# Token mixer of a hybrid block: attention scores between the two halves of the output product, and the softmax ahead of the residual's second addition

## The chip, the core and the metric

The kernel runs on one core of a Trainium2 chip. The core has a matrix engine (TensorE, "PE" in the rows, with its weight loads as "PEld"), a vector engine (VectorE, "DVE"), an engine for activation functions (ScalarE, "ACT"), a general engine (GpSimd, "POOL"), and SyncE ("SP"), which here does nothing but issue DMAs. Each runs its own instructions in order; semaphores order them against one another. The metric is the device time of one execution in microseconds. The kernel before was run three times: 1713.45, 1718.0 and 1719.99, median 1718.0.

## The reference

One layer over 2048 tokens of width 1024, all in float32:

```python
h = x + token_mixer(rms_norm(x, norm1_w), ...)       # 1
h = h + hier_moe(rms_norm(h, norm2_w), ...)          # 2: 32 experts, top 2 inside the best group
y = rms_norm(h, final_norm_w)

# token_mixer: one projection z = u @ w_in + b_in, its columns dealt out to two head groups
log_a = log_sigmoid(lr_a @ gla_w_a2 + gla_b_a2) / 16
o_a = gla_chunked(q_a, k_a, v_a, log_a)              # 4 heads, chunks of 64, running state
o_a = rms_norm_per_head(o_a) * silu(g_a)
s = q_b @ k_b.T * d**-0.5 - slope * |i - j|          # 8 heads, window of two chunks
p = softmax(concat([s, sink]))[..., :-1]
o_b = p @ v_b
return concat([o_a, o_b]) @ w_out
```

The change lies wholly in the token mixer, in the order in which its work is issued.

## The kernel before

The mixer works on 16 tiles of 128 tokens (`NT` = 16) in a software pipeline. `pipeline` calls, for each engine, one step function (`pe_iter`, `act_iter`, `dve_iter`, `pool_iter`, `sp_iter`) for i = 0 to 17. Steps 2 to 13 come from a hardware loop of two steps a turn; the others are written out. Inside a step the order of the work on each engine is the order of the code: no scheduler moves anything. Step i projects tile i and computes its scores, finishes attention, gating and output product of tile i - 1, and routes tile i - 2. A "general" step is one with new and old work, 1 to 14 here; `closing` is step 15 and `last` step 16, and both have an order of their own.

The names that the steps of the argument touch, in the order of a general step:

- On PE (`pe_iter`): projection `qk` (L366), the intra-chunk products `att` (L461), the state update `dS` (L472, needs `ke`), projection `v` (L358), the router (L424), projection `g` (L358), the products of linear attention (L502 to L510), of the window attention `ob` (L521, L530, need `pT`), projections `kv` and `qb`, the output product in two column halves, `wo(0)` and `wo(1)` (L389), and `scores` (L408).
- On DVE (`dve_iter`): softmax weights of tile i - 1 (L812 to L828), `turn_h` (L784, turns the residual for the router), the causal copy `attm` (L858), the turn of `pT` (L890), ... then `weigh_keys` (L958 to L965, ends with the weighted keys `keT`), `choose` in two halves of nine steps each (L729 to L751, routing of tile i - 2; none in step 1), `add_h` twice (L796, residual plus output product, one half each), `gates` (L977), `softmax` (L985 to L997: scores plus bias, maximum, its negative), and last `turn_keys` (L972), which writes `ke`.
- On ACT (`act_iter`): the decays (L676 to L680), `square_h` (L605, sum of squares of the residual, after both additions), `sigmoid` (L690), the eight exponentials (L701, L702).
- On POOL (`pool_iter`): the reciprocal root for that sum (`rstd_h`, L1034 and L1036), then the gate product `gm` (L1064, L1066).
- On SP (`sp_iter`), in this order at the end of a step: four stores of `keT` to DRAM, the store of the residual tile (`h_dram<-h_sb`, L294, waits for both additions by `h_ready`), the load of the regrouped keys (`decays_keys_gates<-ke_dram`, L297), and four loads of the residual in quarters (`u2T<-h_dram`, L302, wait for the store of the residual). `turn_keys` waits for the load of L297 by `ke_moved`; `dS` of the next step waits for `turn_keys` by `ke_ready`.

After the mixer come some 40 us of routing arithmetic and then the experts, which use none of the changed code. PE's banks (PSUM) go round by a table, `JOBS`; a job waits until the engine that read the bank's former content is done with it: `v` for the second `add_h` of the step before, `g` for `attm`.

Of the kernel before, what the change touches and what calls it, by code (L numbers as in the profile page):

```python
# [26 lines left out]
NT = SEQ // P  # L27
KD = D // P
CHUNK = 64
EPS = 1e-6  # L30
HA, DK, DV, LOWRANK = 4, 64, 128, 16
# [88 lines left out]
def mixer(nc, sem, bank, A, C, scratch, ctx):  # L120
# [219 lines left out]
    def pe_iter(pe, i, par):  # L340
        bk = {name: bank[k % 8] for k, (name, _, _) in enumerate(JOBS)}

        def on(name):
            k = INDEX[name]
            if not runs(k, i):
                return False
            for s, n in bank_free(k, i):
                wait(pe, s, n)
            return True
# [25 lines left out]
        def wo(n, chunks):  # L375

            if chunks[0] == HA:
                if not on(f"wo{n}"):
                    return
                if isinstance(i, int) and i == 1 and n == 0:  # L380
                    wait(pe, sem("w_out_loaded"), W_OUT)
                    wait(pe, sem("late_consts"), LATE)
                wait(pe, sem("ob_taken"), 2 * i)
            elif not runs(INDEX["wo0"], i):
                return
            for k in chunks:
                if k == 0:
                    wait(pe, sem("mixAT_taken"), i)
                m = pe.matmul(bk[f"wo{n}"][:, :], mixT[:, k, :], w_out[:, k, n * 512:(n + 1) * 512],  # L389
                              start=k == HA, stop=k == HA - 1)  # L390
            if k == HA - 1:
                m.then_inc(sem("wo_done"), 1)
# [7 lines left out]
        def scores():  # L400
            for gg in range(2):
                if on(f"s{2 * gg}") and on(f"s{2 * gg + 1}"):
                    wait(pe, sem("qbT_ready"), i + 1)
                    wait(pe, sem("kb_ready"), i + 1)
                    for m_ in range(2):
                        for a in range(2):
                            r = slice(64 * a, 64 * a + 64)
                            m = pe.matmul(bk[f"s{2 * gg + a}"][:, m_ * WK:(m_ + 1) * WK], qbT[r, 2 * gg + m_, :], kb[r, gg, :],  # L408
                                          start=True, stop=True)
                            if m_ == 1:  # L410
                                m.then_inc(sem("s_done"), 1)
# [20 lines left out]
        last, closing = isinstance(i, int) and i == NT, isinstance(i, int) and i == NT - 1  # L432
# [129 lines left out]
        if closing:  # L562
            wo(0, range(HA, KD))
            scores()
            wo(0, range(HA))
            wo(1, (*range(HA, KD), *range(HA)))
        elif last:
            wo(0, range(HA))
            router_sum(bank[5])
            wo(1, range(HA))  # L570
        else:
            for n in range(2):
                wo(n, (*range(HA, KD), *range(HA)))
            scores()
        if closing:
            keys(i)

# [3 lines left out]
    def act_iter(act, i, par):  # L581
        old = not isinstance(i, int) or 1 <= i <= NT
        new = not isinstance(i, int) or i < NT
# [16 lines left out]
        def square_h(t, half):  # L600
            wait(act, sem("h_ready"), 2 * t + 2)
            wait(act, sem("ssg_ready"), 2 * i)
            if last:
                wait(act, sem("ss2_ready"), t)
            act.activation(junk[:, :], h[:, half, :], ACT.Square, accum_out=ss[:, 8:9]).then_inc(sem("ss2_ready"), 1)  # L605

        closing, last = isinstance(i, int) and i == NT - 1, isinstance(i, int) and i == NT
# [75 lines left out]
            wait(act, sem("dS_done"), 2 * i)  # L683
            act.activation(ke[:, :], BK["keT"][:, 0:QKA], ACT.Copy).then_inc(sem("ke_ready"), 1)

        if old and not closing:
            square_h(i - 1, 1 - par)
        def sigmoid():
            wait(act, sem("lsg_ready"), i + 1)
            act.activation(g_t[:, :], g_t[:, :], ACT.Exp).then_inc(sem("sig_ready"), 1)  # L690
# [2 lines left out]
        if new:  # L693
            if not opening:
                sigmoid()
            if opening:
                copy_keys()

            wait(act, sem("nm_ready"), i + 1)
            for hh in range(HB):  # L700
                act.activation(sc[:, hh, :], sc[:, hh, :], ACT.Exp, bias=nm[:, hh:hh + 1], accum_out=sums[:, hh:hh + 1])  # L701
            act.activation(esink, esink, ACT.Exp).then_inc(sem("exps_ready"), 1)  # L702
            if closing:
                copy_keys()
            if opening:
                sigmoid()
# [46 lines left out]
    def dve_iter(v_, i, par):  # L753
        old = not isinstance(i, int) or 1 <= i <= NT
        new = not isinstance(i, int) or i < NT
# [37 lines left out]
        def add_h(t, n, half):  # L793
            wait(v_, sem("wo_done"), 2 * t + n + 1)
            hs = h[:, half, n * 512:(n + 1) * 512]
            dve.tensor_tensor(hs, BK[f"wo{n}"][:, :], hs, ALU.add).then_inc(sem("h_ready"), 1)  # L796

        closing, last = isinstance(i, int) and i == NT - 1, isinstance(i, int) and i == NT
# [176 lines left out]
        def gates():  # L975
            wait(v_, sem("g_ln"), i + 1)
            dve.scalar_tensor_tensor(g_t[:, :], g[:, :], 0.0, g_t[:, :], ALU.min, ALU.subtract).then_inc(sem("lsg_ready"), 1)  # L977
# [21 lines left out]
        if closing:  # L999
            softmax()  # L1000
            gates()
            weigh_keys()
            wait(v_, sem("xr_loaded"), 16 * i)
            add_h(i - 1, 0, 1 - par)
        elif isinstance(i, int) and i == 0:
            softmax()
            weigh_keys()
            gates()
        else:
            if new:  # L1010
                weigh_keys()
            if old:
                wait(v_, sem("xr_loaded"), 16 * i)
                for n in range(2):
                    if old2 and not (last and n == 1):
                        if n == 0:
                            v_.wait_ge(sem("logits_ready"), i - 1)
                        choose(v_, i - 2, n)
                    add_h(i - 1, n, 1 - par)
            if new:  # L1020
                gates()
                softmax()
                turn_keys()


    def pool_iter(po, i, par):

        old = not isinstance(i, int) or 1 <= i <= NT
        new = not isinstance(i, int) or i < NT
        pool = nc.gpsimd  # L1030

        def rstd(ready, done, n_ready, n_step, src, dst, width, count, *also):
            wait_apart(po, rider, (sem(ready), n_ready), *also)
            pool.tensor_scalar(src, src, 1.0 / count, EPS, ALU.mult, ALU.add).then_inc(sem("mean_steps"), 1)  # L1034
            wait(po, sem("mean_steps"), n_step)
            pool.tensor_tensor(dst, src, neghalf[:, 0:width], ALU.pow).then_inc(sem(done), 1)  # L1036

        late = {NT - 1: 0, NT: -2}.get(i, 1) if isinstance(i, int) else 1

        def rstd_x(t, x_step):  # L1040
            rstd("ss1_ready", "rstd1_ready", t + 1, x_step, ss[:, 0:1], ss[:, 1:2], 1, D,
                 (sem("diag_ready"), t))

        def rstd_h(n, h_step):
            rstd("ss2_ready", "rstd2_ready", n, h_step, ss[:, 8:9], ss[:, 9:10], 1, D,
                 (sem("v2_ready"), n - 1), (sem("logits_ready"), n - 1))

        if isinstance(i, int) and i == 0:
            rstd_x(0, 1)
        if not isinstance(i, int) or i + 1 < NT:  # L1050
            rstd_x(i + 1, 2 if isinstance(i, int) and i == 0 else 3 * i)
        if old:
            rstd("ssg_ready", "rstdg_ready", 2 * i, 3 * i + late, ss[:, 4:8], ss[:, 12:16], HA, DV,
                 (sem("mixA_ready"), i - 1))
            if isinstance(i, int) and i == NT:
                rstd_h(i - 1, 3 * i - 1)
            if not (isinstance(i, int) and i == NT - 1):
                rstd_h(i, 3 * i if isinstance(i, int) and i == NT else 3 * i + late + 1)
        if new:
            if isinstance(i, int) and i == 0:  # L1060
                wait(po, sem("late_consts"), LATE)
            wait(po, sem("mixA_ready"), i)
            wait(po, sem("sig_ready"), i + 1)
            pool.tensor_tensor(gm[:, :], g[:, :], g_t[:, :], ALU.mult).then_inc(sem("gm_step"), 1)  # L1064
            po.wait_ge(sem("gm_step"), i + 1)
            pool.tensor_tensor(gm[:, :].rearrange("p (a b) -> p a b", a=HA), gm[:, :].rearrange("p (a b) -> p a b", a=HA),  # L1066
                               gnorm[:, None, :].to_broadcast([P, HA, DV]), ALU.mult).then_inc(sem("gm_ready"), 1)

    return loads, act_loads, sp_iter, pe_warm, pe_iter, act_iter, dve_iter, pool_iter


# [904 lines left out]
```

## Time and profile before

| | |
|---|---|
| profiled execution, its own time | 1719.35 us |
| its span | 1717.5 us |
| PE busy | 1667.0 us (97%) |
| DVE busy | 746.9 us (43%) |
| ACT busy | 476.6 us (28%) |
| POOL busy | 526.0 us (31%) |
| mean granted clock of TensorE | 0.991 of full speed |

Mixer: from the start to about 894 us; routing to about 932 us; experts to the end. One general step takes 54.1 us. A row of the timeline gives the start of an instruction or of a run of equal ones, how long it lasts, its engine and source line, and in brackets for how long the engine was idle before it and what ended that. Busy time on PE is modelled for the end of each matmul.

### The profile page before, as it was taken

The numbers are of one execution on the slowest core, as the hardware profiler recorded it, in microseconds if no ns is written. First come the engines' busy times: TensorE is split into PE (matmuls) and PEld (weight loads), VectorE is DVE, ScalarE is ACT, GpSimd is POOL, SyncE is SP. The second block draws the span as 40 slices with busy tenths as digits, with TensorE's granted clock in tenths as the row PEclk, the third lists the DMA queues.
The fourth block names the chain that finished last, engine by engine and source line by source line (L and its number), as shares of the span: only waits on it lengthen the run. The fifth ranks groups of instructions, "written<-read, shape, count | busy, mean of one in ns | idle before, by whom it ended". The sixth has DMA issues, their size and how long they took to land.

```text
span 1717.5 us, 30945 instructions
## 1 busy us (share of the span) xinstructions
PE 1667.0 (97%) x10740; PEld 1220.9 (71%) x10741; DVE 746.9 (43%) x1756; ACT 476.6 (28%) x1258; POOL 526.0 (31%) x617
## 2 busy tenths in 40 slices
PE   8899999999999999999998899999999999999996
PEld 6667676676756667576657688688778787878784
DVE  1444556544555445555466323332333333333323
ACT  1444333433233342443333111111111111111111
POOL 0101011010110101011012446556565555655553
PEclk9999999999999999999999999999999999999998
DMA  9732233323433234322234879989999999999995
GB/s 345 187 113 69 88 125 116 100 72 98 127 116 92 72 105 128 116 81 79 86 122 151 298 270 366 331 302 344 336 352 360 317 332 326 358 328 355 332 326 168
DMA packets 180051, 360.23 MB, mean 210 GB/s; under 512 B 34806, under 2 KB 65883, under 8 KB 180005
## 3 DMA queue, kind: packets, MB, share of 16 engines
q1 hardware_dynamic: 152980, 304.25, 53.1%
q0 software_dynamic: 26160, 55.26, 9.2%
q8 instruction: 30, 0.49, 0.1%
q10 hardware_dynamic: 864, 0.10, 0.0%
q14 instruction: 17, 0.13, 0.0%
HBM read 311.52 MB, written 76.68 MB: 226 GB/s over the span
## 4 chain that ended last, share of the span: by engine, by line
PE 77%; issue 8%; DMA 5%; DVE 3%; SPq 3%; POOL 2%; ACT 1%; DVEq 0%; ACTq 0%; POOLq 0%
PE bank L366 14%; PE bank L358 13%; PE bank L389 13%; PE bank L1515 10%; PE bank L1502 10%; PE bank L1520 8%; DMA h_dram<-sums_quarters,movec 2%; DMA sums_quarters<-h_dram,movec 2%; PE bank L408 1%; PE bank L521 1%; PE bank L424 1%; SPq L223 1%; POOL xg L1422 1%; PE bank L502 1%; ACT L1566 1%
## 5 line engine op out<-in xcount | busy, mean ns | idle before, releaser
L1502 PEld LDWEIGHTS bank<-xT,wts 128*128 128x128 f32 x2048 | 253.8, 194 | 34.1 <-issue 28.0
L366 PE MATMUL bank<-uT,w_in_sb 128*128 128x128 f32 x2304 | 274.2, 277 | 0.6 <-DMA w_in_sb<-w_in_in 0.6
L366 PEld LDWEIGHTS bank<-uT,w_in_sb 128*128 128x128 f32 x2304 | 263.6, 192 | 12.7 <-issue 10.4
L1502 PE MATMUL bank<-xT,wts 128*128 128x128 f32 (+2 forms) x2048 | 259.2, 287 | 13.8 <-issue 6.0
L358 PE MATMUL bank<-w_in_sb,uT 128*128 128x512 f32 (+1 forms) x768 | 262.3, 494 | 4.9 <-DVE attm L858 2.8
L1515 PE MATMUL bank<-xT,wts 128*128 128x128 f32 (+2 forms) x2048 | 249.8, 283 | 1.9 <-DVE hT L1619 1.9
L1515 PEld LDWEIGHTS bank<-xT,wts 128*128 128x128 f32 x2048 | 246.7, 192 | 2.1 <-DVE hT L1619 2.1
L1034 POOL TENSOR_SCALAR ss<-ss 128x1 f32<-128x1 f32 (+1 forms) x48 | 9.7, 202 | 741.9 <-ACT junk L605 405.5
L1520 PE MATMUL bank<-wts,hT 128*128 128x512 f32 x512 | 232.2, 597 | 0.0
L389 PE MATMUL bank<-w_out_sb,mixT 128*128 128x512 f32 x512 | 223.2, 593 | 0.8 <-ACT mixT L631 0.8
L1422 POOL DMA_INDIRECT xg<-v_dram,idxm x165 | 195.4, 1185 | 67.8 <-issue 32.0
L358 PEld LDWEIGHTS bank<-w_in_sb,uT 128*128 128x128 f32 x768 | 126.9, 190 | 119.2 <-issue 112.5
L389 PEld LDWEIGHTS bank<-w_out_sb,mixT 128*128 128x128 f32 x512 | 95.8, 190 | 115.0 <-issue 113.8
L1520 PEld LDWEIGHTS bank<-wts,hT 128*128 128x128 f32 x512 | 92.8, 190 | 99.5 <-issue 99.4
L1619 DVE TENSOR_TENSOR hT<-bank,sg 128x160 f32<-128x160 f32 x128 | 41.4, 324 | 244.4 <-PE bank L1515 229.7
L1576 ACT ACTIVATE squares<-sums_quarters 128x256 bf16<-128x256 f32 x32 | 13.3, 416 | 398.5 <-DVE sums_quarters L1627 348.2
L1643 DVE SCALAR_TENSOR_TENSOR rows<-sums,means,fw 128x1024 f32<-128x1024 f32 x32 | 41.1, 1284 | 170.8 <-issue 139.5
L1635 DVE SCALAR_TENSOR_TENSOR sums<-bank,gatec,sums 128x512 f32<-128x512 f32 x64 | 47.7, 748 | 68.5 <-PE bank L1520 57.9
L1566 ACT ACTIVATE sg<-bank 128x160 f32<-128x160 f32 x128 | 38.8, 303 | 120.8 <-PE bank L1502 95.8
L701 ACT ACTIVATE sc<-sc,sm 128x192 f32<-128x192 f32 x128 | 56.3, 440 | 47.3 <-DVE sm L997 47.3
L1597 DVE STREAM_TRANSPOSE xT<-xg 128x640 f32<-128x640 f32 x66 | 55.3, 838 | 14.0 <-DMA xg<-v_dram,idxm 13.2
L1416 POOL COPY idxm<-idxq 128x5 int32 (+1 forms) x33 | 18.9, 572 | 138.3 <-DVEq L1602 109.8
(263 smaller groups left out, 1737.8 us busy)
## 6 DMA issues: line engine op xcount, KB each, us to landing
wts<-w_gate_in SPq DMA_DIRECT2D x32, 2048.0 KB
wts<-w_up_in SPq DMA_DIRECT2D x32, 2048.0 KB
wts<-w_down_in SPq DMA_DIRECT2D x32, 2048.0 KB
p_dram<-decays_keys_gates SPq DMA_DIRECT2D x60, 192.0 KB, 3.2
pT<-p_dram SPq DMA_DIRECT2D x15, 768.0 KB, 4.3
x_sb<-x_in SPq DMA_DIRECT2D x16, 512.0 KB, 3.5
xT_in<-x_t_in SPq DMA_DIRECT2D x16, 512.0 KB, 4.8
h_sb<-x_in SPq DMA_DIRECT2D x16, 512.0 KB, 5.1
```

What stands on the lines that cost most here:

```text
L358: m = pe.matmul(bk[name][:, col:col + hi - lo], uT[:, k, :], w_in[:, k, lo:hi], start=k == 0, stop=k == KD - 1)
L366: m = pe.matmul(bk[name][0:hi - lo, col:col + P], w_in[:, k, lo:hi], uT[:, k, :], start=k == 0, stop=k == KD - 1)
L389: m = pe.matmul(bk[f"wo{n}"][:, :], mixT[:, k, :], w_out[:, k, n * 512:(n + 1) * 512], start=k == HA, stop=k == HA - 1)
L701: act.activation(sc[:, hh, :], sc[:, hh, :], ACT.Exp, bias=nm[:, hh:hh + 1], accum_out=sums[:, hh:hh + 1])
L1422: po.indirect_dma_start(out=xq[:, t * CAP:(t + 1) * CAP], in_=quarters(scratch["v2"]), out_offset=None, in_offset=bass.IndirectOffsetOnAxi ...
L1502: m = pe.matmul(G[m_ % 2][:, 0:w], wg[:, k, m_ * P:(m_ + 1) * P], xT[:, k, 0:w], start=k == 0, stop=k == KD - 1)
L1515: m = pe.matmul(U[m_ % 2][:, 0:w], wu[:, k, m_ * P:(m_ + 1) * P], xT[:, k, 0:w], start=k == 0, stop=k == KD - 1)
L1520: m = pe.matmul(bank_[:, :], hT[:, k, rows], wd[:, k, half * 512:(half + 1) * 512], start=k == 0, stop=k == KF - 1, skip_group_check=True)
L1566: act.activation(sg[:, m_, 0:n_], G[m_ % 2][:, 0:n_], ACT.Silu).then_inc(sem(pre + "sg_ready"), 1)
L1597: nc.vector.transpose(xT[:, ks, 0:MAIN].rearrange("p k (t j) -> p t k j", j=TAIL), xq.rearrange("p (t k i) -> p t k i", t=PIECES, k=KD)[:, ...
L1619: nc.vector.tensor_tensor(hT[:, m_, 0:n_], U[m_ % 2][:, 0:n_], sg[:, m_, 0:n_], ALU.mult)\
L1635: nc.vector.scalar_tensor_tensor(base[:, cols], YB[half][:, :], gatec[:, 0:1], base[:, cols], ALU.mult, ALU.add)\
```

## The change

Four moves, all inside the mixer's steps:

1. PE, general steps: `scores()` stands between `wo(0)` and `wo(1)`, not behind both.
2. DVE, general steps: `gates()` and `softmax()` stand ahead of the second `add_h` (behind the second half of `choose`), not behind it. `turn_keys()` stays last.
3. ACT, general steps: `square_h` stands behind the exponentials, not ahead of `sigmoid`. In the steps without new work it keeps its place.
4. POOL, general steps: `rstd_h` stands behind the gate product, not ahead of it.

SP's order is the same as before.

```diff
@@ pe_iter
         else:
-            for n in range(2):
-                wo(n, (*range(HA, KD), *range(HA)))
+            wo(0, (*range(HA, KD), *range(HA)))
             scores()
+            wo(1, (*range(HA, KD), *range(HA)))
@@ act_iter
-        if old and not closing:
-            square_h(i - 1, 1 - par)
+        if last or isinstance(i, int) and i > NT:
+            if old:
+                square_h(i - 1, 1 - par)
+
         def sigmoid():
...
             act.activation(esink, esink, ACT.Exp).then_inc(sem("exps_ready"), 1)
+            if old and not closing:
+                square_h(i - 1, 1 - par)
@@ dve_iter
                         choose(v_, i - 2, n)
+                    if n == 1 and new:
+                        gates()
+                        softmax()
                     add_h(i - 1, n, 1 - par)
             if new:
-                gates()
-                softmax()
                 turn_keys()
@@ pool_iter
-            if not (isinstance(i, int) and i == NT - 1):
+            if not new:
                 rstd_h(i, 3 * i if isinstance(i, int) and i == NT else 3 * i + late + 1)
...
+        if old and new and not (isinstance(i, int) and i == NT - 1):
+            rstd_h(i, 3 * i + late + 1)
```

PE in the hardware loop, end of one step and start of the next, as it stands before. L389 is the output product (16 matmuls for both halves), L408 the scores, L366 the projection `qk`, L461 `att`, L472 `dS`:

```order
79 L389 MATMUL bank<-w_out_sb,mixT 128x512 x16
80 L66 REGISTER_ALU
81 L408 MATMUL bank<-kb_sb,qbT 128x192 x8
82 L66 ISA
83 L366 MATMUL bank<-uT,w_in_sb 128x128 x32
84 L72 ISA
85 L461 MATMUL bank<-qdkiT 64x64 x8
86 L472 MATMUL bank<-v_sb,ke 64x128 x8
```

The same place now:

```order
80 L389 MATMUL bank<-w_out_sb,mixT 128x512 x8
81 L66 REGISTER_ALU
82 L408 MATMUL bank<-kb_sb,qbT 128x192 x8
83 L389 MATMUL bank<-w_out_sb,mixT 128x512 x8
84 L66 ISA
85 L366 MATMUL bank<-uT,w_in_sb 128x128 x32
86 L72 ISA
87 L461 MATMUL bank<-qdkiT 64x64 x8
88 L472 MATMUL bank<-v_sb,ke 64x128 x8
```

The scores moved ahead of eight of the sixteen matmuls; how many instructions there are, and what follows the output product, did not change.

DVE in the same loop, around the end of `choose`, before. L750 and L751 are the last two steps of `choose`, L796 the second `add_h`, L977 `gates`, L985 the first instruction of `softmax`:

```order
153 L750 TENSOR_TENSOR OHs<-OH 128x32
156 L751 TENSOR_TENSOR OHcum<-OHcum,OHs 128x32
157 L796 TENSOR_TENSOR h_sb<-bank,h_sb 128x512
158 L977 SCALAR_TENSOR_TENSOR decays_keys_gates<-g_sb,decays_keys_gates 128x512
160 L985 SCALAR_TENSOR_TENSOR sc<-bank,alibi 128x2x192
```

The same place now (lines are numbered 4 higher there):

```order
154 L754 TENSOR_TENSOR OHs<-OH 128x32
157 L755 TENSOR_TENSOR OHcum<-OHcum,OHs 128x32
158 L981 SCALAR_TENSOR_TENSOR decays_keys_gates<-g_sb,decays_keys_gates 128x512
160 L989 SCALAR_TENSOR_TENSOR sc<-bank,alibi 128x2x192
```

The second `add_h` no longer stands between `choose` and `gates`; it comes behind the last instruction of `softmax` and directly ahead of `turn_keys`.

SP in the loop, which is the same in both: the store of the residual stands ahead of the load of the keys.

```order
100 L291 DMA ke_dram<-decays_keys_gates 32x4x64 [waits ke_moved,keT_ready,first_consts]
101 L291 DMA ke_dram<-decays_keys_gates 32x4x64 x3
102 L294 DMA h_dram<-h_sb 128x1024 [waits h_ready,first_consts]
103 L297 DMA decays_keys_gates<-ke_dram 128x256 [waits ke_moved,first_consts]
```

Nothing moved here, and SP issues in order.

## Rows read from the trace of the kernel before

**Rows 1.** Table of windows, PE alone: window, length, busy (count), granted clock, DMA share, GB/s.

```profile
60.00:114.00 54.00, 49.25 (x263) 1.00 0.40 119
168.00:860.00 692.00, 692.00 (x4321) 1.00 0.33 101
```

**Rows 2.** Timeline of PE and PEld, step 5 and the start of step 6.

```profile
309.81 13.90 PE L389 MATMUL bank<-w_out_sb,mixT 128*128 128x512 f32 x32
...
325.14 7.41 PE L366 MATMUL bank<-uT,w_in_sb 128*128 128x128 f32 x64
332.71 0.44 PEld L472 LDWEIGHTS bank<-v_sb,ke 64*64 64x64 f32 x16
333.32 7.13 PE L358 MATMUL bank<-w_in_sb,uT 128*128 128x512 f32 x16
...
341.38 7.13 PE L358 MATMUL bank<-w_in_sb,uT 128*128 128x512 f32 x16
350.16 1.08 PE L521 MATMUL bank<-pT,vb_sb 128*64 128x256 f32 x8
```

**Rows 3.** Timeline of DVE, the same stretch.

```profile
324.48 0.68 DVE L796 TENSOR_TENSOR h_sb<-bank,h_sb 128x512 f32<-128x512 f32 x1
325.08 0.68 DVE L977 SCALAR_TENSOR_TENSOR decays_keys_gates<-g_sb,decays_keys_gates 128x512 f32<-128x512 f32 x1
325.68 1.95 DVE L985 SCALAR_TENSOR_TENSOR sc<-bank,alibi 128x384 f32<-128x384 f32 x4
...
329.45 0.48 DVE L994 TENSOR_TENSOR sm<-sm,sinks_sb 128x8 f32<-128x8 f32 x1
...
330.12 0.44 DVE L972 STREAM_TRANSPOSE ke<-decays_keys_gates 128x256 f32<-128x256 f32 x1
333.98 0.17 DVE L812 TENSOR_TENSOR sm<-sm 128x8 f32<-128x8 f32 x1 [3.43 <-ACT sm L702]
...
336.97 1.23 DVE L784 STREAM_TRANSPOSE u2T<-u2T 128x1024 f32<-128x1024 f32 x1
...
338.76 1.25 DVE L858 COPY_PREDICATED attm<-causal,bank 64x128 f32<-64x128 int32 x4
...
346.56 1.78 DVE L890 STREAM_TRANSPOSE pT<-pT 128x1536 f32<-128x1536 f32 x1 [1.97 <-DMA pT<-p_dram]
```

**Rows 4.** Timeline of SP's DMA issues, the same stretch.

```profile
325.30 0.36 SPq L294 DMA_DIRECT2D h_dram<-h_sb  x1
325.76 0.38 SPq L297 DMA_DIRECT2D decays_keys_gates<-ke_dram  x1
328.37 1.87 SPq L302 DMA_DIRECT2D u2T<-h_dram  x4
...
331.84 0.35 SPq L262 DMA_DIRECT2D xT_in<-x_t_in  x1
336.38 2.26 SPq L267 DMA_DIRECT2D p_dram<-decays_keys_gates  x4
```

**Rows 5.** Line L297, the load of the keys: its issues, and issue to landing.

```profile
L297 SPq DMA_DIRECT2D decays_keys_gates<-ke_dram x14: 377/378/1640, 108.5 to 812.2; - x14
DMA to landing us min/median/max: 2.7/2.8/3.6
```

**Rows 6.** Issues and landings, page: KB each, median us from issue to landing.

```profile
u2T<-h_dram SPq DMA_DIRECT2D x60, 128.0 KB, 2.8
ke_dram<-decays_keys_gates SPq DMA_DIRECT2D x56, 32.0 KB, 1.6
```

**Rows 7.** Line L994 of DVE (min/median/max ns), and step 5 on ACT and POOL.

```profile
L994 DVE TENSOR_TENSOR sm<-sm,sinks_sb x16: 167/478/496, 55.4 to 859.0; 128x8 f32<-128x8 f32 x16
326.25 0.61 ACT L690 ACTIVATE decays_keys_gates<-decays_keys_gates 128x512 f32<-128x512 f32 x1
327.28 1.27 POOL L1064 TENSOR_TENSOR gm<-g_sb,decays_keys_gates 128x512 f32<-128x512 f32 x1
328.63 1.27 POOL L1066 TENSOR_TENSOR gm<-gm,gnorm_sb 128x512 f32<-128x512 f32 x1
```

## The prediction

> **What bounds the kernel now.** I read the table of windows first. From 168 to 860 us PE is busy 692.00 of 692.00 us, at full granted clock [rows 1]. That is steps 2 to 15 of the mixer but for their edges: TensorE alone sets the time there, one step takes what its matmuls take, and nothing that makes another engine earlier can shorten it. The window around step 1 has 4.75 us of idle PE (54.00 - 49.25) [rows 1]; its causes lie in step 0, whose order the change leaves alone. So the question is not what the earlier softmax gains but whether a result that PE needs now comes later than PE gets there.
>
> Then the timelines of step 5, engine by engine. On PE [rows 2] the output product starts at 309.81 and ends near 323.7, `qk` starts at 325.14, the weights of `dS` are loaded at 332.71, `v` starts at 333.32, `g` at 341.38, `ob` at 350.16. On DVE [rows 3] the second `add_h` starts at 324.48 although the product's half was nearly done by then; `gates` at 325.08, `softmax` from 325.68, `turn_keys` at 330.12. On SP [rows 4] the store of the residual goes out at 325.30, 0.82 after the start of that `add_h`, and the load of the keys 0.46 behind it, at 325.76. The load lands 2.8 later in the median, at 328.56 [rows 5]; `turn_keys` came to it 1.56 after that and did not wait.
>
> **The change part by part.**
>
> *Scores between the halves.* PE does the same matmuls. The scores need `qb` and the key copies, which were there long before: they would start about 6.9 us sooner (half of 13.90), near 316.8 [rows 2]. What they free is not used, though: DVE is in `weigh_keys` and then in `choose` until 324.48, where the second `add_h` begins the moment `choose` lets it [rows 3]. `gates` takes that slot, so `softmax` is earlier by 0.60 us only (325.68 - 325.08), not by seven. A switch of matmul shape more per step I put at nothing: it falls into the wait below; without that cover I would put it at 0.1 us a step, since 16 + 8 matmuls took 15.33 in all (325.14 - 309.81) [rows 2].
>
> *The second `add_h` behind `softmax`.* It moves later by what now stands ahead of it: 0.60 for `gates` and 4.44 for `softmax` (330.12 - 325.68), 5.04 in all [rows 3]. Of the softmax the small maximum L994 takes 0.478 in the median and 0.167 at the least [rows 7]. In step 5 it starts at 329.45, inside POOL's second gate product (328.63 to 329.90) [rows 3, 7]; the cheap case is step 0, at 55.4. After the change `sigmoid` no longer stands behind `square_h`: it can start at about 325.2, when `gates` is done, in place of 326.25, and POOL's two products of 1.27 then run from about 326.0 to 328.6, while L994 comes at 329.45 - 0.60 = 328.85 [rows 3, 7]. So I take 0.31 off: `add_h` moves by 4.73. Both ends stay: 4.73 if POOL is done, 5.04 if not, which is worth 13 x 0.31 = 4.0 us over the steps counted below.
>
> The Trainium skill (SBUF — State Buffer, "Who interferes with whom") says that VectorE's tensor_tensor contends with GpSimd's reads when both its inputs are in SBUF, and that a reduction never does. By that L994 is dear in the one order and cheap in the other; the trace agrees, as far as 0.478 beside POOL and 0.167 without can show it. By the opposite, a price of L994's own, the sum would be 4 us more.
>
> *What hangs on it.* Behind the waiting store of the residual SP holds the load of the keys; behind that load DVE holds `turn_keys`; behind `turn_keys` PE holds `dS`. Worked out for step 5: store 325.30 + 4.73 = 330.03; load 325.76 + 4.73 = 330.49; landed, at 2.8, 333.29 [rows 4, 5]; `turn_keys` takes 0.44, to 333.73 [rows 3]; the signal from DVE to PE I put at 0.08 (SP answered `add_h` in 0.14, 325.16 to 325.30), to 333.81. PE wanted `dS` at 332.71 [rows 2]. PE waits **1.10 us**, and everything behind it starts 1.10 later, with no idle time behind it that could give it back [rows 1]. The chain starts from PE's own work (the decays come from the projection of the same step) and ends on PE, so each step pays anew.
>
> How often: `turn_keys` runs 14 times, as the load does (x14, steps 1 to 14) [rows 5]. In step 1 there is no `choose`, and with the scores early the softmax is over before the second half of the product is: `add_h` then starts about when `qk` does, and add_h 0.68 + 0.14 to the store + 0.46 to the load + 3.6 (the longest landing) + 0.44 + 0.08 = 5.4 us, less than the 7.57 from `qk` to `dS` (332.71 - 325.14) [rows 2 to 5]. So 13 times: 13 x 1.10 = **14.3 us**.
>
> The landing is the least sure term. Rows of this line say 2.7 to 3.6 [rows 5]; the neighbouring load of the same size has 2.8, a store a quarter of the size 1.6 [rows 6]. I take 2.8, since store and load still go out as the same pair 0.46 apart. At 3.6 a step costs 1.90 (24.7 in all), at 1.6 nothing (1.10 - 1.20 is below zero).
>
> The Trainium skill (DMA: Bandwidth & Descriptors, "Anatomy of one DMA — SWDGE (gpsimd) path") puts a DMA at about 2.0 us plus its bytes over 436 GB/s. For 128 KB that is an estimate of 2.3 us, which would make the sum about 8 us. The row's least value, 2.7, is above it, so I stay with the row.
>
> *`square_h` and `rstd_h` later.* The exponentials end about 0.6 sooner, at 333.4 (DVE was released by them at 333.98 [rows 3]); `square_h` takes about 1.1 (from the end of `add_h`, 325.16, to `sigmoid`, 326.25) and POOL's two small instructions about 1.0 (to the gate product, 327.28) [rows 3, 7]: ready by 335.5. They are needed for scaling the residual, just behind `turn_h` (336.97 to 338.20) [rows 3]. Hidden. *The four loads of the residual in quarters* go out at about 333.1 in place of 328.37; the last is issued about 1.5 later and lands 2.8 after that, near 337.5, while `turn_h` would be ready at about 336.8 [rows 3, 4, 6]. DVE waits some 0.7, `attm` is copied by about 340.7, and PE, itself 1.10 late, wants it for `g` at 342.5 [rows 2, 3]. *The stores of the softmax weights* come behind these loads and two more in SP's order. The last of those two was out at 332.19 and would be out at 336.92; with some 0.4 to the next issue the stores go out at 337.3, 0.9 late (before: 336.38) [rows 4]; `pT` was turned at 348.34, 1.8 ahead of `ob` at 350.16 [rows 2, 3], and 1.10 + 1.8 - 0.9 leaves 2.0. *`v`* waits for the second `add_h`: 329.9 against 333.32 [rows 2]. None of these reaches PE.
>
> Sum against the profiled execution: 1719.35 + 14.3 = 1733.7. That execution is 1.35 above the median of the runs (1718.0), so for a median I say **1733 us**.
>
> **The rivals.**
>
> *The keys come in time; no change.* For it: PE's wait rests on one landing, and only 1.10 us are asked. It decides from a landing of 1.7 us or less. Against: none of the 14 landings was below 2.7 [rows 5]. Then `dS` starts on time, PE stays at 692 of 692, and the time is that of before, 1718 to 1719: not slower, on the other side of the forecast.
>
> *A second wait behind the first.* The residual's loads, `turn_h` and `attm` have 1.8 us left to `g` by my reckoning (340.7 against 342.5). Four loads that meet the traffic of two others and land 3 us late would cost another 1.2 per step: 13 x 2.3 = 30, 1748. For it: the longest chain behind `add_h` now has three DMAs one after another. Against: DMA share in these steps is 0.33 [rows 1].
>
> *The earlier softmax pays.* It could do so only where PE waits for the softmax's product. That is step 1's window, 4.75 us of idle PE [rows 1], fed by step 0. If all of it went and no wait came, 1713: this is inside what I call no change.
>
> **How the numbers follow.** Forecast, keys late with one wait per step: 0.70. Second wait on top: 0.13. No wait: 0.13. Something that pays more than I can find: 0.04. The likeliest case's own range is 1727 (landing nearer 2.3) to 1744 (landing 3.3 and L994 dear). For 8 in 10 I reach down to 1721 and up to 1746. A difference of 0.5% (8.6 us) is about what a measurement of this kernel can tell from none. Slower by more than that: 0.83; within: 0.13; faster: 0.04.
>
> **What would show it.** In the profile after: in steps 2 to 14 a wait of PE's L472 for DVE's `turn_keys`, 13 times about 1.1 us, none in step 1; before `turn_keys` an idle time of DVE that ends with the landing of the keys, some 3.3 us; the store of the residual 4.7 later against `choose` than before; L994 near 0.17; `softmax` only 0.6 earlier. A step then takes 55.2 us in place of 54.1. I am wrong if PE has no wait at `dS`, if it waits at the router, `g` or `ob`, or if the experts' stretch, which the change does not touch, carries the difference.

## The result, and where the time went

The changed kernel takes 1736.38 us in the median of three runs (1731.5 to 1738.24), the kernel before 1718.0: 1.0113 of it, with a 95% interval of 1.0085 to 1.0141. In other rounds (e10 below) the ratio was 1.0088, 1.0064 to 1.0113. So the change costs about 1%. The profiled execution has a span of 1729.5 us against 1717.5.

TensorE's waits in the changed kernel, stretch from 114 to 876 us (what waited, for what, us in total, times, longest):

```profile
PE bank L472 <- DVE ke L976: 12.5, 13, 1.2
```

That is the only wait there: `dS` for `turn_keys`, 13 times. The kernel before had none from 168 to 860 us [rows 1]. The table of windows, PE alone, after:

```profile
114.00:168.00 54.00, 54.00 (x338) 1.00 0.28 88
168.00:872.00 704.00, 691.51 (x4309) 1.00 0.31 100
```

PE has 12.5 us of idle time in 704 where it had none in 692 [rows 1], at a granted clock of 1.00 as before.

Step 5 of the changed kernel on PE (start, length, line; idle before it and what ended that), which answers to [rows 2]:

```profile
312.91 7.03 PE L389 MATMUL bank<-w_out_sb,mixT 128*128 128x512 f32 x16
319.88 1.57 PE L408 MATMUL bank<-kb_sb,qbT 64*128 64x192 f32 x16
321.38 7.13 PE L389 MATMUL bank<-w_out_sb,mixT 128*128 128x512 f32 x16
328.35 7.31 PE L366 MATMUL bank<-uT,w_in_sb 128*128 128x128 f32 x64
336.97 0.67 PE L472 MATMUL bank<-v_sb,ke 64*64 64x128 f32 x16 [0.92 <-DVE ke L976]
345.63 7.13 PE L358 MATMUL bank<-w_in_sb,uT 128*128 128x512 f32 x16
354.41 1.08 PE L521 MATMUL bank<-pT,vb_sb 128*64 128x256 f32 x8
```

On DVE, which answers to [rows 3]. L981 is `gates`, L989 the start of `softmax`, L998 the small maximum, L800 the second `add_h`, L976 `turn_keys`, L788 `turn_h`, L862 `attm`, L894 the turn of `pT`, L794 the taking of the router's logits:

```profile
327.59 0.69 DVE L981 SCALAR_TENSOR_TENSOR decays_keys_gates<-g_sb,decays_keys_gates 128x512 f32<-128x512 f32 x1
328.19 1.94 DVE L989 SCALAR_TENSOR_TENSOR sc<-bank,alibi 128x384 f32<-128x384 f32 x4
...
331.96 0.17 DVE L998 TENSOR_TENSOR sm<-sm,sinks_sb 128x8 f32<-128x8 f32 x1
...
332.32 0.68 DVE L800 TENSOR_TENSOR h_sb<-bank,h_sb 128x512 f32<-128x512 f32 x1
336.38 0.45 DVE L976 STREAM_TRANSPOSE ke<-decays_keys_gates 128x256 f32<-128x256 f32 x1 [3.38 <-DMA decays_keys_gates<-ke_dram]
...
340.72 1.25 DVE L788 STREAM_TRANSPOSE u2T<-u2T 128x1024 f32<-128x1024 f32 x1 [0.80 <-DMA u2T<-h_dram]
...
342.52 1.24 DVE L862 COPY_PREDICATED attm<-causal,bank 64x128 f32<-64x128 int32 x4
...
351.59 1.78 DVE L894 STREAM_TRANSPOSE pT<-pT 128x1536 f32<-128x1536 f32 x1 [2.75 <-DMA pT<-p_dram]
353.29 0.21 DVE L794 SCALAR_TENSOR_TENSOR logits<-bank,ss,b_r_sb 128x36 f32<-128x36 f32 x1
```

And SP's issues, which answer to [rows 4]:

```profile
333.13 0.36 SPq L294 DMA_DIRECT2D h_dram<-h_sb  x1
333.59 0.38 SPq L297 DMA_DIRECT2D decays_keys_gates<-ke_dram  x1
336.18 1.87 SPq L302 DMA_DIRECT2D u2T<-h_dram  x4
...
340.20 2.46 SPq L267 DMA_DIRECT2D p_dram<-decays_keys_gates  x4
...
347.36 0.34 SPq L273 DMA_DIRECT2D pT<-p_dram  x1
```

The chain reads off these rows: `add_h` at 332.32, store 0.81 later, load 0.46 behind the store, landed at 336.38, `turn_keys` to 336.83, `dS` at 336.97. Between `add_h` at 332.32 and the load's landing DVE does nothing for 3.38 us, because only `turn_keys` is left to it. From the start of the output product to `dS` PE now takes 24.06 us (336.97 - 312.91), before 22.95 (its matmul started at 332.76, the weights 0.05 earlier [rows 2]). That is 1.11 us more, of which the row counts 0.92 as idle: the `dS` before started 0.28 behind the start of `att` (332.48), whose matmuls take 0.46, so the two overlapped by 0.18, and a `dS` that waits for DVE loses this overlap as well.

For the whole stretch that the change touches I measure from step 2's `qk` to step 16's `att`. Their starts are 108.64 and 866.52 before, a stretch of 757.9 us, and 108.22 and 881.33 after, 773.1: **15.2 us longer, a mean of 1.17 for each of the 13 waits** (12.5 idle and about 0.2 of lost overlap at each). The same measure is used for every experiment below. It came out at 773.5 when the change was profiled once more (e10), while the rest of an execution moves by more than that: the experts alone, which run the same code, took 784.8 us in the profile before (span less the start of their first matmul, 932.69), 781.9 after and 775.4 in e10.

### The profile page after: what moved, and what is told of

It reads as the page before. It is cut to its first block, busy times and chain, and to the rows that moved or that the text cites. A ratio compares the mean times of both kernels' runs of the same rounds, so it can differ in the third digit from the quotient of the medians.

```text
span 1729.5 us, 30945 instructions
## 1 busy us (share of the span) xinstructions
PE 1668.1 (96%) x10740; PEld 1220.6 (71%) x10741; DVE 743.3 (43%) x1756; ACT 476.2 (28%) x1258; POOL 541.0 (31%) x617
## 4 chain that ended last, share of the span: by engine, by line
PE 66%; DVE 10%; ACT 8%; issue 8%; SPq 3%; DMA 3%; POOL 1%; DVEq 0%; another core or an unknown queue 0%; ACTq 0%; POOLq 0%
PE bank L358 14%; PE bank L1522 13%; PE bank L1509 12%; PE bank L1527 10%; PE bank L366 7%; PE bank L389 2%; DMA decays_keys_gates<-ke_dram 2%; DVE sc L989 1%; DVE sm L996 1%; PE bank L1544 1%; ACT L676 1%; ACT L670 1%; ACT L659 1%; PE bank L521 1%; PE bank L424 1%
## 5 line engine op out<-in xcount | busy, mean ns | idle before, releaser
L366 PEld LDWEIGHTS bank<-uT,w_in_sb 128*128 128x128 f32 x2304 | 264.8, 192 | 16.1 <-issue 13.8
L366 PE MATMUL bank<-uT,w_in_sb 128*128 128x128 f32 x2304 | 272.7, 276 | 0.5 <-DMA w_in_sb<-w_in_in 0.5
L389 PE MATMUL bank<-w_out_sb,mixT 128*128 128x512 f32 x512 | 227.0, 596 | 0.8 <-ACT mixT L631 0.8
L389 PEld LDWEIGHTS bank<-w_out_sb,mixT 128*128 128x128 f32 x512 | 94.7, 190 | 111.5 <-issue 110.2
L1069 POOL TENSOR_TENSOR gm<-g_sb,decays_keys_gates 128x512 f32<-128x512 f32 x16 | 20.4, 1276 | 437.1 <-ACT decays_keys_gates L692 437.1
L1039 POOL TENSOR_SCALAR ss<-ss 128x1 f32<-128x1 f32 (+1 forms) x48 | 21.7, 452 | 365.6 <-ACT junk L588 128.0
```

What stands on the lines that cost most here:

```text
L366: m = pe.matmul(bk[name][0:hi - lo, col:col + P], w_in[:, k, lo:hi], uT[:, k, :], start=k == 0, stop=k == KD - 1)
```

## The experiments

The theory (T): the second addition is late; SP holds the keys' load behind the store that waits for it; `turn_keys` and `dS` follow. The rivals: (R1) the late addition, with the late sum of squares, holds TensorE through the residual's own path; (R2) the split of the output product by the scores costs it. The times in the expectations start from 1718.0 for the kernel before; in the rounds of the experiments it took 1715.5 to 1715.8 in the median, so a time is to be read with some 2 us off. Each is best judged by its ratio.

**e1: the keys' load ahead of the store.** The changed kernel, one edit on SP (the `if` above each pair of lines, which goes with it, is left out here):

```diff
+        wait_apart(sp, rider, (sem("ke_moved"), 80 * i - 16))
+        sp.dma_start(keT[:, :], scratch["ke"]).then_inc(sem("ke_moved"), 16)
         wait_apart(sp, rider, (sem("h_ready"), 2 * i))
         sp.dma_start(tile_rows(scratch["h"], i - 1), h[:, 1 - par, :]).then_inc(sem("h_stored"), 16)
-        wait_apart(sp, rider, (sem("ke_moved"), 80 * i - 16))
-        sp.dma_start(keT[:, :], scratch["ke"]).then_inc(sem("ke_moved"), 16)
```

> The changed kernel, with one edit on SP: the load of the regrouped keys goes out ahead of the store of the residual, so it no longer waits for the second addition. Theory T (the keys' load is held back behind that store, turn_keys behind the load, dS behind turn_keys): the load goes out about 3 us after weigh_keys, turn_keys starts right behind the second addition without waiting, no wait of TensorE at dS in any step, a step back from 55.3 to about 54.2 us, time 1718 to 1721, equal to before. Rival R1 (the late addition holds TensorE through the residual's own path: store, quarter loads, turn_h, attm or the late sum of squares): the wait stays or moves to the router, g or ob, and the time stays near 1734 to 1737. Rival R2 (splitting the output product by the scores costs it): time stays near 1734.

Measured: 1.0011 of the kernel before (0.9995 to 1.0028), no difference that can be told. SP's issues and then PE's waits in e1:

```profile
323.47 0.34 SPq L294 DMA_DIRECT2D decays_keys_gates<-ke_dram  x1
331.14 0.36 SPq L297 DMA_DIRECT2D h_dram<-h_sb  x1
...
337.42 0.35 SPq L262 DMA_DIRECT2D xT_in<-x_t_in  x1
337.96 2.48 SPq L267 DMA_DIRECT2D p_dram<-decays_keys_gates  x4
...
345.51 0.34 SPq L273 DMA_DIRECT2D pT<-p_dram  x1
```

```profile
PE bank L521 <- DVE logits L794: 3.4, 8, 1.0
```

The load goes out 7.7 us ahead of the store, and no wait for `turn_keys` is left: T holds, R1 and R2 as the whole cause fall. But the stretch is 762.3 us, still 4.5 longer than before. In its place a second path ends on PE: `ob` waits, up to 1.02 us. The row names L794, which takes the router's logits out of the bank that `ob` writes next (`JOBS`); it stands behind the turn of `pT` on DVE. In step 5 the load of `pT` went out only at 345.51, `pT` was turned from 350.23 to 352.01, L794 ended at 352.14, and `ob` started at 352.39:

```profile
350.23 1.78 DVE L894 STREAM_TRANSPOSE pT<-pT 128x1536 f32<-128x1536 f32 x1 [4.49 <-DMA pT<-p_dram]
351.93 0.21 DVE L794 SCALAR_TENSOR_TENSOR logits<-bank,ss,b_r_sb 128x36 f32<-128x36 f32 x1
...
352.39 1.08 PE L521 MATMUL bank<-pT,vb_sb 128*64 128x256 f32 x8 [1.02 <-DVE logits L794]
```

The late store of the residual thus reaches PE by way of SP's queue and the softmax weights: a path of R1's kind, though not by the stations that R1 named, and hidden in the changed kernel behind the wait at `dS`.

e1 also shows what the keys' load costs by itself. Issued 7.7 us ahead of the store it landed in 2.1 us in the median (1.9 to 2.2), against 2.8 (2.7 to 2.9) right behind the store in the changed kernel. Its line in e1:

```profile
DMA to landing us min/median/max: 1.9/2.1/2.2
```

**e9: and the x loads behind the weights' stores.** Added to e1, the loads of `x` and `xT` (L259, L262) stand behind the four stores of the softmax weights (L267).

> The changed kernel, with the keys' load ahead of the residual's store, and the two loads of the next x tile behind the four stores of the softmax weights. In the kernel with the first edit alone TensorE waited 0.2 to 1.0 us at ob in at least 8 steps: the stores went out 1.5 us after they were ready and took 5.1 us to land in place of 3.2, behind and beside these two loads. T2 (that queue and that traffic are the second path): the stores go out at once and land in 3 to 4 us, the wait at ob is gone, the mixer ends 2 to 3 us sooner than with the first edit alone, and a step takes 54.23 us. Rival: the load of pT now meets the x loads in its turn and lands no sooner; the wait at ob stays.

Measured: 1.0027 (1.0009 to 1.0045), an interval that just excludes no difference; stretch 760.0 us: half of what e1 had left over is gone. The waits listed for PE at `ob` fell from 3.4 us in 8 steps to 0.6 in 2. The issues and landings in the window of step 5 (KB each, median us from issue to landing), first e1, then e9:

```profile
p_dram<-decays_keys_gates SPq DMA_DIRECT2D x4, 192.0 KB, 5.1
pT<-p_dram SPq DMA_DIRECT2D x1, 768.0 KB, 4.6
```

```profile
p_dram<-decays_keys_gates SPq DMA_DIRECT2D x4, 192.0 KB, 3.1
pT<-p_dram SPq DMA_DIRECT2D x1, 768.0 KB, 7.5
```

The stores land in 3.1 us, as in the kernel before (3.2), and the load of `pT` goes out 3.8 us sooner, counted from `qk` (342.43 - 327.03 against 345.51 - 326.35); then it meets the x loads itself and takes 7.5 in place of 4.6, so `pT` is there only 0.9 sooner. In step 5 `ob` starts 9.00 us behind `g`, in e1 9.87, and 8.78 where it does not wait (e4). Theory and rival were both half right, and the whole time is no better than e1's: 2.4 us of stretch are below what these rounds resolve.

**e2: the scores alone.** The kernel before, with `wo(0)`, `scores()`, `wo(1)` in the general steps.

> The kernel before, with the scores between the halves of the output product and nothing else. T: no new wait, since the addition keeps its place; only the switch of shapes, 0.11 us in each of 14 steps (15.44 against 15.33 us from the product's start to the next step's), 1.5 us in all: 1719 to 1720, no wait at dS. R2: the whole cost is here, near 1734.

Measured: 1.0002 (0.9989 to 1.0014), stretch 757.7 us against 757.9. R2 falls, and so does the 0.11 us a step that I had charged: product and scores do take 15.44 in place of 15.33, but the `qk` behind them takes 7.31 in place of 7.41. The addition did not quite keep its place: the second half of the product now ends behind the scores, DVE stood 0.87 us for it, and `add_h` came 15.64 us behind the start of the product in place of 14.67. That is a delay of 0.97, inside the slack that e4 and e5 measure below.

**e3: the softmax move alone.** The kernel before, with `gates()` and `softmax()` ahead of the second `add_h` on DVE and nothing else.

> The kernel before, with gates and softmax ahead of the second addition on VectorE and nothing else: scores stay behind the whole product, square_h and rstd_h keep their places. T: the addition is later by 4.7 to 5.0 us (the scores arrive only at about 325.15, just when the softmax would start), so TensorE waits at dS 1.1 to 1.4 us in each of 13 steps and the time is 1732 to 1737. The exponentials end about 2 us later, since square_h now stands ahead of them and waits for the addition; of that I expect nothing on TensorE, at most a few tenths at ob. R2: no cost, 1718.

Measured: 1.0077 (1.0062 to 1.0093), stretch 774.8 us, 16.9 more than before. PE's waits:

```profile
PE bank L472 <- DVE ke L972: 13.9, 14, 1.5
```

The move on DVE is enough to bring the whole cost. There is a 14th wait, and it is the one in step 1 (0.41 us idle at 116.86): with the scores behind the product the softmax starts later in step 1, where no `choose` covers it. e6 below differs from e3 in the scores alone and has 13 waits, and a stretch 1.2 us shorter. That is the one thing on PE that the earlier scores buy in the changed kernel.

**e4 and e5: the second addition inside the softmax.** The changed kernel, with `add_h` called from `softmax` at one of two places (in outline; the lines marked `# e4` and `# e5` stand for one call each, in one run each, and the call behind `softmax` is gone):

```diff
                 # four score additions (1.98 us)
+            add_h(i - 1, 1, 1 - par)        # e4
             dve.tensor_reduce(m_, sc[:, :, :], AX.X, ALU.max)
+            add_h(i - 1, 1, 1 - par)        # e5
                 # three small operations
```

> The changed kernel, with the second addition placed inside the softmax, behind its four score additions and ahead of the maximum. T as a sum: the addition moves 0.60 + 1.98 = 2.6 us in place of 4.7; the path had 3.6 to spare (4.73 less 1.10), so there is no wait at dS, and the time is 1718 to 1721. If any delay of the store costs in proportion (no threshold), a step pays 2.6/4.7 of what it pays now, and the time is near 1727.

> The changed kernel, with the second addition inside the softmax, behind the 1.75 us maximum and ahead of the three small operations. With a threshold of 3.6 us of delay: the addition moves 0.60 + 1.98 + 1.79 = 4.37, so TensorE waits at dS about 0.65 us (after the 0.11 that the split output product takes of it), a step is 0.8 us longer than before, 13 steps give 10 us, time 1726 to 1729. If the delay counted only as a whole (all or nothing), 1731 to 1736 as with the full move.

Measured, e4: 1.0000 (0.9983 to 1.0017), stretch 757.7, no wait at `dS`. e5: 1.0051 (1.0031 to 1.0072), stretch 767.0, 9.1 us more, 0.70 a step. PE's waits and DVE's `gates` and `add_h` in e5:

```profile
PE bank L472 <- DVE ke L976: 6.5, 12, 0.6
```

```profile
328.15 0.68 DVE L981 SCALAR_TENSOR_TENSOR decays_keys_gates<-g_sb,decays_keys_gates 128x512 f32<-128x512 f32 x1
...
332.40 0.68 DVE L800 TENSOR_TENSOR h_sb<-bank,h_sb 128x512 f32<-128x512 f32 x1
```

The delay of `add_h`, counted from the slot that `gates` took, is 2.58 in e4, 4.25 in e5 (332.40 - 328.15) and 4.73 in the changed kernel (332.32 - 327.59); the cost of a step is 0, 0.70 and 1.17. The costs are means over 13 steps. The last two give nearly the same slack, 3.55 and 3.56 us, and the first lies below it. e5's expectation, 4.37 of delay and 0.8 a step, came out a little high. So a cost in proportion, without a threshold (e4 near 1727), and all or nothing (e5 above 1731) both fall.

**e6: squares and reciprocal root as before.** The changed kernel, with `square_h` ahead of `sigmoid` on ACT and `rstd_h` ahead of the gate product on POOL again.

> The changed kernel, with ScalarE's square_h ahead of sigmoid and GpSimd's rstd_h ahead of the gate product again. T: the wait at dS stays at about 1 us in 13 steps, since neither is on the way from the addition to the keys; time as for the change, 1730 to 1737. The exponentials now end about 2 us later, because ScalarE stands at square_h until the addition is done; the weights' stores go out later and the 1.0 us that pT had to spare is used up, so up to 0.5 us a step at ob may come on top. Rival R1 (the late sum of squares is what costs): the time falls back towards 1718.

Measured: 1.0082 (1.0048 to 1.0117), stretch 773.6 against 773.1, and PE waits at `dS` 13 times, 13.0 us in all. These two moves neither cause the loss nor save anything. The exponentials did end 2.2 us later, counted from `qk` (338.38 - 328.61 against 335.96 - 328.35), yet `ob` did not wait in the general steps: `pT` was turned by 353.93, `ob` came at 354.69.

**e8: an edit of the opening.** The kernel before, with `gates` ahead of `weigh_keys` on DVE and `sigmoid` ahead of the key copy on ACT, in step 0 alone.

> The kernel before, with an edit of step 0 alone: gates ahead of weigh_keys on VectorE, sigmoid ahead of the copy of the keys and of the exponentials on ScalarE. GpSimd's gate product then ends before the exponentials do, and the softmax weights of step 1 need not wait 2.9 us for it; TensorE's 2.8 us wait for attm at g in step 1 goes, the wait at ob of 1.9 us stays or shrinks. Mixer 2.8 to 4.7 us shorter, time 1711 to 1715 against a before of 1716 to 1718, 0.2%, at the edge of what five rounds can tell. If the wait at g has another cause, nothing.

Measured: 1.0010 (0.9990 to 1.0030), no difference. In the trace the wait at `g` in step 1 is gone, as the theory had it: DVE no longer stands 2.92 us for POOL's gate product. PE's wait at `ob` in e8, step 1:

```profile
78.65 1.08 PE L521 MATMUL bank<-pT,vb_sb 128*64 128x256 f32 x8 [2.23 <-DVE pT L889]
```

The wait for `pT` stays, 2.23 against 1.95. `qk` of step 2 starts at 107.16 in place of 108.64, 1.5 us sooner where 2.8 to 4.7 were expected, which the runs can't tell. Part of the gain was lost ahead of it: `v` of step 1 began at 60.74 in place of 59.62, behind a stretch from 48 to 56 us with a granted clock of 0.71 and 0.86. No version that I ran beats the kernel before measurably.

**e10: the change again.**

> The changed kernel once more, unaltered, on the chip and in the rounds of this call. Two things of its first profile are to be told apart from chance: in step 1 the granted clock was 0.89 for 12 us where the kernel before had 1.00, and the experts' stretch, which the change does not touch, was 2.9 us shorter. If both are chance, they differ again here, while the stretch from step 2's qk to step 16's att is 773.1 us as before (15.2 more than the kernel before, 757.9). Time 1730 to 1737, ratio 1.008 to 1.011. If they belong to the change, both come back.

Measured: 1731.11 against 1715.8, 1.0088 (1.0064 to 1.0113), stretch 773.5. The experts' stretch differed again, so it is chance. The lower clock in step 1 came back: in the window from 68 to 82 us the granted clock was 0.88 again, against the expectation. Over the eleven executions profiled it was 0.88 in the change, e3, e4, e6, e9 and e10, 0.97 in e2 and e5, and 1.00 in the kernel before, e1 and e8. I still do not put it down to the change: all that the change moves stands behind this window (the first of it, the scores of step 1, comes near 100 us), e1 holds all four moves and stayed at 1.00, and e4 at 0.88 runs at the speed of the kernel before. With one profile of most kernels this is argued and not shown.

## Why the prediction came out as it did

The time said was 1733, the ratio 1.0087; measured 1736.38 and 1.0113, and, again, 1.0088. The stretch's 15.2 us on 1718.0 are 1733.2; the other 3 us of the first measurement lie within the scatter of whole executions. By its steps:

- **What bounds the kernel.** PE without a gap in steps 2 to 15, so nothing earlier can pay: e2 makes the scores earlier, e4 the end of the exponentials as well (by 0.3 us, counted from the output product), and both gain nothing.
- **The wait at `dS`, 13 x 1.10 = 14.3.** Measured 13 x 1.17 = 15.2. Shown as the cause by e1 and e3, and its threshold by e4 and e5. The terms: the addition moved by 4.73 (4.73 said); store and load 0.81 and 0.46 behind (0.82 and 0.46); landing 2.8 in the median of 14, as taken, and 2.9 at most; `turn_keys` 0.45 (0.44); signal to PE 0.11 (0.08 said). The sum took step 5 for all: from `att` to `att` a step of that half of the loop takes 55.25 to 55.30 us, one of the other half 55.36 to 55.51, before 54.11 or 54.12. The estimate of 2.3 us that the prediction took from the Trainium skill (DMA: Bandwidth & Descriptors, "Anatomy of one DMA — SWDGE (gpsimd) path") and set aside is for DMAs that GpSimd issues, while SP issues this one. Setting it aside was right here for another reason: the load alone landed in 2.1 us (e1), and 0.7 more came with the store just ahead of it.
- **L994 at 0.167 once POOL is done with the gate product.** So it was: 0.166 to 0.168 in all 16 cases.
- **The split of the output product.** I put it at nothing because the wait covers it, and at 0.1 without that cover. The second half was wrong: e2, which has no cover, shows nothing, since `qk` gives the 0.10 back. Nor did I see that it puts the end of the product's second half, and with it an addition that keeps its place, 1 us later.
- **`turn_h` and `attm`.** DVE waits 0.80 for the quarters (0.7 said), and `attm` is there 1.87 us ahead of `g` (345.63 - 343.76; 1.8 said).
- **The step that failed: 2.0 us left ahead of `ob`.** It was 1.0 (`pT` turned by 353.37, `ob` at 354.41), and 0.9 to the end of L794, which I had left out. I had shifted the stores' issue by SP's queue but kept their landing at that of [rows 4]'s time. The issue was right: 340.20 is 337.10 on the clock of the rows before, since step 5's output product starts 3.10 later here, and I had said 337.3. But there they went out right beside the loads of `x` and `xT`, and took 5.1 us to land in place of 3.2. A second wait was nearer than its 0.13 says, though at `ob` and not at `g`, where the rival had it; e1 shows it, once the first wait no longer hides it.
- **The clock.** I took step 1 as untouched at full clock. In the changed kernel's profile `g` there took 8.76 us in place of 7.13. It hid most of itself: `ob` no longer had to wait for `pT`, and `qk` of step 2 was not later than before.

## What to carry to other kernels

Where the bound engine had no gap, an earlier result was worth nothing and a later one cost all that exceeded its slack; so list, for each instruction that a reordering pushes back, what stands behind it on its own queue and in the DMA queue that waits for it. A queue that issues in order couples transfers that have nothing to do with one another: here a store held a load for which a third engine, and then TensorE, stood. And if a wait is removed, the next one may be just behind it, where its slack was paid for by the first.

## What the runs showed of the hardware

- A DMA's time to land depends on what goes out beside it. Of the four stores each of 192 KB landed in 3.2 us with SP's loads done before, 5.1 us in their midst, 3.1 again with them behind (e9), where the 768 KB load then took 7.5 in place of 4.6. The keys' load of 128 KB took 2.1 us by itself (e1) and 2.8 right behind a store of 512 KB.
- Waits of about 1 us, 13 times in 760 us, left the granted clock at 1.00. The wait of 2.81 us for `attm` in step 1 was followed by a window with a mean of 0.88 or 0.97 in eight of the ten profiled executions that had it, so for part of it TensorE ran at the lower of its two levels, 1.2 GHz; in e8, without that wait, it stayed at 1.00. It also stayed there in two executions that had the wait, so the wait alone doesn't settle it. Nor does it take so long a wait: behind one of about 1.7 us in step 0 (for `qbT`, in all eleven) the clock was 0.76 in e4 and 0.71 in e8 from 48 to 52 us, and 1.00 in the others. The Trainium skill (TensorE: Matmul & The Clock Gate, "What's actually happening") says that the clock follows how busy the array has been recently, and that how many matmuls run slow varies from run to run with the phase at the kernel's start; eight of ten fits that, and no run here shows the phase.
- Contention with GpSimd, which I had looked for on L994 alone, goes both ways. In step 5 of the changed kernel its one-column multiplication took 1.23 us, in the kernel before 0.19, beside DVE's product of two SBUF operands (POOL, then DVE):

```profile
337.34 1.23 POOL L1039 TENSOR_SCALAR ss<-ss 128x1 f32<-128x1 f32 x1 [5.64 <-ACT junk L605]
...
337.29 1.23 DVE L828 TENSOR_TENSOR decays_keys_gates<-sc,sm 128x1024 f32<-128x1024 f32 x1
```
